# Attention steps in pairs: two behind the fourth and two behind the eighth k of a unit, instead of one behind every second k

## The chip, the cores and the metric

One Trainium2 chip, one of its cores. The time is that of one execution of the kernel on the device, in microseconds (us). Five engines work side by side, each with its own list of instructions that it works off in order: TensorE (PE in the profile; its weight loads are PEld), VectorE (DVE), ScalarE (ACT), GpSimd (POOL) and SyncE (SP), which here only starts DMAs. They wait for each other by semaphores alone.

## The reference

One layer of a decoder on 512 tokens of width 1024, all in float32:

```
h = RMSNorm(x);  proj = h @ w_in            # columns: A attention | B gated recurrence | C attention
ya = dilated sliding-window softmax attention, 6 heads of 64, with relative-position bias
yb = HGRN2 gated linear recurrence, 4 heads
yc = block-sparse softmax attention, 6 heads of 64, with bias
x += concat(ya, yb, yc) @ w_out
x += (silu(g) * v) @ w_down,  g, v = causal depthwise conv of RMSNorm(x) @ w_up
x += sigmoid(RMSNorm(x) @ w_pg) * (p @ w_pe);  out = RMSNorm(x)
```

The change touches only the order in which the twelve heads of ya and yc are worked off beside `h @ w_in`. At 512 tokens both kinds of attention are plain causal attention with a table of biases: per head softmax(q k^T + bias) v.

## The kernel before

Every weight matrix is worked off in *units*: a unit is 128 output columns (eight k of 128 rows each). For each k TensorE does three products of 512 columns (`products`, lines 570 to 572: high part by high part, high by low, low by high), because each float32 operand is split in two parts. Units 0 to 29 are `w_in`; 12 to 29 are, three by three, q, k and v of one pair of heads: unit 12+3p is q, 13+3p is k, 14+3p is v of pair p. Units 30 and 31 are the first two of `w_out` (`PROJ` is 30).

While TensorE works on unit u (slot u), the other engines treat the result of unit u-1 and prepare the weights of unit u+2:

- VectorE: `take` (L1425, or L1452 for q) moves the accumulator of u-1 out of its bank, after the unit's last product; `split_lo` (L1370) makes the low part of the weights of u+2, in slots 19 to 28 behind the first attention step of the slot; `split_piece` (L1503 for q; L1507 and L1508 for k) makes the parts of q and k, one head behind the second step and one behind the third.
- ScalarE: `split_hi` (L985) makes the high part of the weights of u+2 at the start of the slot, `split_piece` the high parts of q and k.

The attention itself is cut in 48 steps (`STEPS`): a step is one head and one tile of 128 queries, tile 3 (512 keys) first, then 2, 1, 0, two heads in turn, so eight steps make a pair of heads. The work is hung behind the products of TensorE as 52 *ticks*, four in each slot from 19 to 31. Tick m (`tick`, L715 to 721) is on TensorE: the transposes of step m-4 (`step_turn`, L693, one for each 128 keys), at every eighth tick (m = 12, 20, 28, 36, 44, the first of slots 22, 24, 26, 28, 30) the 40 products with the values (`values_of_pair`, L710), and the scores of step m (`step_score`, L679 and L681). Between the engines a step runs so: scores (PE), `step_logits` with the bias and the row's extreme (DVE L1593), exponential (ACT L1120), `step_invert` (DVE L1599, put behind the logits of the step after), scaling (POOL L1910), transposes (PE L693), copy out (`step_keep`, ACT L1128). The transposes of step n wait for the scaling of step n and for the copy of step n-2 (two banks, `turned[0]` and `turned[1]`); the scores of step n wait for the logits of step n-2; the logits of n wait for the transposes of n-5.

`tick_places` names the k of a slot behind which its four ticks stand. The values of a pair go through one of these banks as well: in the slot behind a v unit (21, 24, 27 and 30), behind the third product group (k = 2, `values_place`), TensorE transposes them (`turn_values`, L665). That waits until VectorE has taken the accumulator of the v unit (`wait_taken`), and until the copies of the steps transposed so far are done (L659 to 661, by `ticks_before_values`). VectorE then copies them (`keep_values`, L1582), and the next transposes of an even step wait for that (L690). `ticks_before_values` counts the ticks that stand at or ahead of k = 2, and VectorE places `keep_values` in its own list by it (L1622, L1637): behind the step that it counts.

VectorE also does `keep_mixed` (L1603, L1605) in the first step of slots 22, 24, 26 and 28, and `b_mix` (L1569 to L1573) of the recurrence behind the fourth step of slots 21 and 22. In slot 29 the k of the last pair is taken and split ahead of the steps, and so is `split_lo` of unit 31.

Of the kernel before, what the change touches and what calls it, by code (L numbers as in the profile page):

```python
# [88 lines left out]
PROJ = len(UNITS)  # L89
# [78 lines left out]

def tick_places(slot):

    return {PROJ - 1: (4, 5, 6, 7), PROJ: (1, 3, 4, 6), PROJ + 1: (0, 1, 2, 3)}.get(slot, (1, 3, 5, 7))


LAST_VALUES = 4
# [14 lines left out]
def ticks_before_values(slot):  # L189

    here = sum(k <= values_place(slot) for k in tick_places(slot)) if slot in TICK_SLOTS else 0
    return TT * sum(s < slot for s in TICK_SLOTS) + here
# [79 lines left out]
def build(nc, a, out):  # L272
    bias_dram = nc.dram_tensor("bias_table", [HEADS, TABLE], F32, kind="Internal").ap()
    with ExitStack() as ctx:
# [287 lines left out]
        def _(pe):  # L562
# [161 lines left out]
            def mixers(slot, k):  # L724
                for at, batch in batches_in(slot):
                    if k == at:
                        if batch[0] == 0:
                            wait_taken(pe, WIDE - 1)
                        for n in batch:
                            b_round(n)  # L730
                if slot == B_OUT_SLOT:
                    if k == 2:
                        b_values(0)
                        b_values(1)
                if slot == B_OUT_SLOT + 1 and k == 2:
                    b_norm_sum(0)
                if slot == B_OUT_SLOT + 1 and k == 5:
                    b_norm_sum(1)
                for at, m in zip(tick_places(slot), ticks_in(slot)):
                    if k == at:  # L740
                        tick(m)
                if slot == TICK_SLOTS[-1] and k == LAST_VALUES:
                    values_of_pair(PAIRS - 1)
                if slot - 1 in V_UNITS and k == values_place(slot):
                    turn_values(slot - 1)
# [1213 lines left out]
```

How the kernel before makes its waits and increments, by code:

```python
        def wait_taken(eng, group, rnd=0):  # L435
            kind, index, _ = GROUPS[group]
            if kind == "x":
                eng.wait_ge(x_ready, index - KT + 1)
            else:
                eng.wait_ge(acc_taken, rnd * UP_ROUND + sum(g[0] != "x" for g in GROUPS[:group + 1]))
# [37 lines left out]
        def decayed(eng, n, done):  # L479
            level, pair = n // 2, n % 2
            eng.wait_ge(b_scored, n - 1)
            if level == 1:
                eng.wait_ge(f_ready, B_HEADS)
                ins = eng.tensor_tensor(b_q[:, pair, :], b_q[:, pair, :], b_f[:, pair, :], ALU.mult)
            else:
                if level >= 3:
                    eng.wait_ge(tot_ready, level - 2)
                s = 1 << (level - 2)
                if level < LEVELS:
                    both = kq_of(pair, [[2048 + s, 2], [2 * s, 512 // s], [1, s]])
                    total = tot_of(level - 2, pair, (1, [[-1, 2], [2, 512 // s], [0, s]]))
                else:
                    both = kq_of(pair, [[2048 + 3 * s, 2], [SEQ, 2], [1, s]])
                    total = tot_of(level - 2, pair, (1, [[1, 2], [4, 2], [0, s]]))
                ins = eng.tensor_tensor(both, both, total, ALU.mult)
            ins.then_inc(done, 1)
# [11 lines left out]
        @block.sync  # L509
# [33 lines left out]
                load_unit(u)  # L543
                if u == DOWN + RAW:
                    sp.wait_ge(prod_ready, FT)
                    sp.dma_start(p_rows, a["p"][0, 0].rearrange("(t p) c -> p t c", p=P)).then_inc(p_in, 16)
```

## Time and profile before

| what | value |
|---|---|
| time, median of 3 runs | 729.57 us (729.42 to 729.65) |
| the profiled execution's own time | 729.35 us |
| its span, first to last instruction | 727.5 us |
| granted TensorE clock, mean | 0.996 |
| PE busy | 716.3 us (98%) |
| DVE busy | 445.0 us (61%) |
| ACT busy | 312.7 us (43%) |
| POOL busy | 136.3 us (19%) |
| DMA, mean | 95 GB/s |

Busy is the time in which an engine had an instruction under way. The chain that ended last, followed back from the end, is 97% PE. Ends of matmuls are modelled and overlap the next one's start, so for PE the distance from start to start is what counts.

### The profile page before, as it was taken

Reading aid. Unit: us, or ns where it says so; the run is one execution under the profiler, and the core shown is the slowest. Engines: PE = TensorE matmul, PEld = TensorE weight load, DVE = VectorE, ACT = ScalarE, POOL = GpSimd, SP = SyncE. Lnnn points to the kernel's source line nnn. Section 1 sums busy time; section 2 is a strip of 40 time slices with the busy share of each in tenths; the row PEclk is TensorE's granted clock in tenths of the full one; section 3 lists DMA queues with packets and bytes.
Section 4 is the critical chain, followed back from the end, with each engine's and each line's share of the span. In section 5 each row is a group of like instructions: output and inputs, shape, how many; then the busy total and the mean of one; then the engine's idle time right before and its main releaser. Section 6 shows DMA issues by size and latency. Waiting matters only on the chain.

```text
span 727.5 us, 10542 instructions
## 1 busy us (share of the span) xinstructions
PE 716.3 (98%) x3939; PEld 590.7 (81%) x3939; DVE 445.0 (61%) x718; ACT 312.7 (43%) x508; POOL 136.3 (19%) x106
## 2 busy tenths in 40 slices
PE   9999999999999999999999999999999999999995
PEld 6778888887888888888888888888888888888884
DVE  4675578487856736577767767767763233234546
ACT  5692223366666644443334334334332222225734
POOL 1015232045665512210110110110110000000002
PEclk9999999999999999999999999999999999999998
DMA  8523222313222204333333233233316323323302
GB/s 270 145 71 106 59 67 76 106 52 103 83 84 76 85 18 123 92 103 100 88 109 94 86 110 92 87 112 90 90 47 188 109 79 109 101 88 115 88 0 117
DMA packets 117426, 69.44 MB, mean 95 GB/s; under 512 B 2819, under 2 KB 112595, under 8 KB 117387
## 3 DMA queue, kind: packets, MB, share of 16 engines
q1 hardware_dynamic: 115374, 65.45, 30.3%
q10 hardware_dynamic: 2012, 3.46, 1.5%
q8 instruction: 26, 0.43, 0.2%
q14 instruction: 14, 0.11, 0.1%
HBM read 66.77 MB, written 2.13 MB: 95 GB/s over the span
## 4 chain that ended last, share of the span: by engine, by line
PE 97%; DVE 1%; ACT 0%; issue 0%; DVEq 0%; ACTq 0%
PE bank L570 26%; PE bank L572 26%; PE bank L571 26%; PE bank L915 2%; PE bank L913 2%; PE bank L914 2%; PE bank L611 2%; PE bank L710 2%; PE bank L693 2%; PE bank L679 1%; PE bank L681 1%; PE bank L645 1%; PE bank L751 1%; PE bank L665 1%; PE bank L925 0%; PE bank L628 0%
## 5 line engine op out<-in xcount | busy, mean ns | idle before, releaser
L570 PE MATMUL bank<-h_hi,w_hi 128*128 128x512 f32 x582 | 231.1, 397 | 0.2 <-DVE scratch L1425 0.2
L572 PE MATMUL bank<-h_hi,w_lo 128*128 128x512 f32 x582 | 227.1, 390 | 0.0
L571 PE MATMUL bank<-h_lo,w_hi 128*128 128x512 f32 x582 | 226.9, 390 | 0.0
L985 ACT ACTIVATE w_hi<-raw 128x1024 fp32r<-128x1024 f32 (+1 forms) x104 | 108.0, 1039 | 264.0 <-PE bank L572 255.9
L1370 DVE TENSOR_TENSOR w_lo<-raw,w_hi 128x1024 fp32r<-128x1024 f32 (+1 forms) x104 | 127.8, 1229 | 89.4 <-ACT w_hi L985 89.4
L570 PEld LDWEIGHTS bank<-h_hi,w_hi 128*128 128x128 f32 x582 | 109.3, 188 | 23.8 <-issue 2.3
L572 PEld LDWEIGHTS bank<-h_hi,w_lo 128*128 128x128 f32 x582 | 109.2, 188 | 23.2
L571 PEld LDWEIGHTS bank<-h_lo,w_hi 128*128 128x128 f32 x582 | 109.4, 188 | 21.3 <-issue 0.5
L1910 POOL TENSOR_SCALAR probs<-probs,row_inv 128x512 f32<-128x512 f32 (+3 forms) x48 | 63.4, 1326 | 73.7 <-DVE row_inv L1599 73.5
L570 PE MATMUL bank<-act_hi,w_hi 128*128 128x512 f32 x176 | 68.6, 390 | 0.0
L572 PE MATMUL bank<-act_hi,w_lo 128*128 128x512 f32 x176 | 68.5, 389 | 0.0
L571 PE MATMUL bank<-act_lo,w_hi 128*128 128x512 f32 x176 | 68.5, 389 | 0.0
L1918 POOL TENSOR_TENSOR conv_v<-conv_g,conv_v 128x512 f32<-128x512 f32 x22 | 28.3, 1288 | 213.3 <-DVE conv_v L1494 213.3
L1425 DVE TENSOR_TENSOR scratch<-bank,r_row 128x512 f32<-128x512 f32 x54 | 37.2, 690 | 44.5 <-PE bank L572 43.1
L572 PEld LDWEIGHTS bank<-act_hi,w_lo 128*128 128x128 f32 x176 | 33.0, 188 | 6.8
L570 PEld LDWEIGHTS bank<-act_hi,w_hi 128*128 128x128 f32 x176 | 33.0, 188 | 6.8
L571 PEld LDWEIGHTS bank<-act_lo,w_hi 128*128 128x128 f32 x176 | 33.0, 188 | 6.8
L1593 DVE CUSTOM_DVE_ANT_0 probs<-bank,bias 128x512 f32<-128x512 f32 (+3 forms) x48 | 23.2, 487 | 23.6 <-PE bank L681 21.2
L1120 ACT ACTIVATE probs<-probs,row_min 128x512 f32<-128x512 f32 (+3 forms) x48 | 27.0, 562 | 24.0 <-DVE row_min L1593 23.8
L990 ACT ACTIVATE h_hi<-x_t,vec_cols 128x512 fp32r<-128x512 f32 x16 | 11.6, 724 | 51.6 <-DVE x_t L1460 51.6
L1933 POOL TENSOR_TENSOR y_rows<-y_rows,conv_v 128x512 f32<-128x512 f32 x1 | 1.3, 1295 | 171.5 <-ACT scratch L1317 171.5
L1128 ACT ACTIVATE probs_t<-bank 128x512 f32<-128x512 f32 (+3 forms) x48 | 20.7, 431 | 17.4 <-PE bank L710 8.7
(249 smaller groups left out, 976.5 us busy)
## 6 DMA issues: line engine op xcount, KB each, us to landing
raw<-in_w_up SPq DMA_DIRECT2D x44, 512.0 KB, 3.7
raw<-in_w_in SPq DMA_DIRECT2D x26, 512.0 KB, 3.8
raw<-in_w_down SPq DMA_DIRECT2D x16, 512.0 KB, 3.4
raw<-in_w_out SPq DMA_DIRECT2D x8, 512.0 KB, 3.4
raw<-in_w_pg SPq DMA_DIRECT2D x8, 512.0 KB, 3.7
bias<-bias_table ACTq DMA_DIRECT2D x6, 512.0 KB, 3.5
raw<-in_w_down SPq DMA_DIRECT2D x8, 384.0 KB, 3.1
x_rows<-in_x SPq DMA_DIRECT2D x4, 512.0 KB, 5.2
```

The source lines that it names most:

```text
L570: pe.matmul(bank, hi, x_hi, start=first, stop=False)
L571: pe.matmul(bank, hi, x_lo, start=False, stop=False)
L572: return pe.matmul(bank, lo, x_hi, start=False, stop=last)
L611: mm = pe.matmul(bank[half * HEAD:(half + 1) * HEAD, c * HEAD:(c + 1) * HEAD], keys[:, at:at + HEAD], queries[:, at:at + HEAD], start=True ...
L985: act.activation(w_hi[:, u % SPLIT, 0:nk * ncol], raw[:, u % RAW, 0:nk * ncol], ACT.Copy)\
L1120: act.activation(probs[:, n % PROBS, 0:keys], probs[:, n % PROBS, 0:keys], ACT.Exp, scale=-1.0, bias=row_min[:, n:n + 1], accum_out=row_su ...
L1128: act.activation(probs_t[:, turned_at(n):turned_at(n) + keys], turned[n % 2][:, 0:keys], ACT.Copy).then_inc(probs_t_ready, 1)
L1370: dve.tensor_tensor(w_lo[:, u % SPLIT, 0:nk * ncol], raw[:, u % RAW, 0:nk * ncol], w_hi[:, u % SPLIT, 0:nk * ncol].bitcast(F32), ALU.subtr ...
L1425: return dve.tensor_tensor(out, bank, r_row[:, :], ALU.mult)
L1593: dve.tensor_tensor_reduce(out=probs[:, n % PROBS, 0:keys], in0=score[n % 2][:, 0:keys], in1=bias[:, pair % 2, head % 2, SEQ - keys:SEQ], ...
L1910: pool.tensor_scalar(probs[:, n % PROBS, 0:keys], probs[:, n % PROBS, 0:keys], row_inv[:, n:n + 1], None, ALU.mult)\
L1918: pool.tensor_tensor(conv_v[:, j % 3, :], conv_g[:, j % 3, :], conv_v[:, j % 3, :], ALU.mult).then_inc(prod_ready, 1)
```

## The change

`tick_places` gives (3, 3, 7, 7) in place of (1, 3, 5, 7) for every slot but 29, 30 and 31: in slots 19 to 28 the first two ticks stand together behind k = 3 and the other two behind k = 7. The places of slots 29 to 31 stay.

```
 def tick_places(slot):
 
-    return {PROJ - 1: (4, 5, 6, 7), PROJ: (1, 3, 4, 6), PROJ + 1: (0, 1, 2, 3)}.get(slot, (1, 3, 5, 7))
+    return {PROJ - 1: (4, 5, 6, 7), PROJ: (1, 3, 4, 6), PROJ + 1: (0, 1, 2, 3)}.get(slot, (3, 3, 7, 7))
```

The number of instructions on each engine stays the same. `ticks_before_values` follows: in slots 21, 24 and 27 no tick stands at or ahead of k = 2 any more, so `turn_values` comes ahead of the slot's first tick on TensorE, waits for one copy fewer, and `keep_values` comes ahead of the slot's first logits on VectorE.

## Rows read from the trace of the kernel before

**Rows 1.** Windows, slots 19 to 31: busy us of PE, PEld, DVE, ACT, POOL; clock; DMA.
```profile
148.00:264.00 116.00, 115.25 (x775) 95.87 (x774) 80.47 (x218) 71.39 (x174) 63.42 (x48) 1.00 0.24 74
```

**Rows 2.** Timeline of PE, slot 23: start us, duration us, instruction.
```profile
182.66 0.49 PE L693 MATMUL bank<-square,probs 128*128 128x128 f32 x3
...
183.16 0.45 PE L570 MATMUL bank<-h_hi,w_hi 128*128 128x512 f32 x1
...
184.59 0.38 PE L693 MATMUL bank<-square,probs 128*128 128x128 f32 x2
...
185.27 0.40 PE L570 MATMUL bank<-h_hi,w_hi 128*128 128x512 f32 x1
...
188.73 0.27 PE L693 MATMUL bank<-square,probs 128*128 128x128 f32 x1
...
189.19 0.39 PE L570 MATMUL bank<-h_hi,w_hi 128*128 128x512 f32 x1
```

**Rows 3.** Timeline of PE, slot 24.
```profile
192.42 0.60 PE L693 MATMUL bank<-square,probs 128*128 128x128 f32 x4
...
195.62 0.40 PE L570 MATMUL bank<-h_hi,w_hi 128*128 128x512 f32 x1
...
196.32 0.60 PE L665 MATMUL bank<-square,sumsq 128*128 128x128 f32 x4
196.68 0.48 PE L570 MATMUL bank<-h_hi,w_hi 128*128 128x512 f32 x1
...
197.45 0.60 PE L693 MATMUL bank<-square,probs 128*128 128x128 f32 x4
...
198.12 0.40 PE L570 MATMUL bank<-h_hi,w_hi 128*128 128x512 f32 x1
```

**Rows 4.** Timeline of DVE, slot 24, the logits of tick 20.
```profile
195.82 0.42 DVE L1593 CUSTOM_DVE_ANT_0 probs<-bank,bias 128x256 f32<-128x256 f32 x1 [2.26 <-PE bank L681]
```

**Rows 5.** Timeline of PE, slot 21, the values' transposes.
```profile
167.18 0.63 PE L665 MATMUL bank<-square,sumsq 128*128 128x128 f32 x4 [0.76 <-issue]
```

**Rows 6.** Timeline of ACT, slot 21.
```profile
166.72 0.36 ACT L1128 ACTIVATE probs_t<-bank 128x256 f32<-128x256 f32 x1
```

**Rows 7.** Timeline of DVE, slot 21, the take of unit 20.
```profile
165.33 0.67 DVE L1425 TENSOR_TENSOR sumsq<-bank,r_row 128x512 f32<-128x512 f32 x1
```

**Rows 8.** Timelines of PE and DVE, slot 30: the values' transposes and copy.
```profile
252.25 0.60 PE L665 MATMUL bank<-square,sumsq 128*128 128x128 f32 x4
```
```profile
252.89 0.69 DVE L1582 COPY v_tok<-bank 128x512 f32<-128x512 f32 x1 [0.62 <-PE bank L665]
```

**Rows 9.** Timeline of DVE, slots 22 to 24: b_mix, logits 16, take of unit 23.
```profile
183.65 0.67 DVE L1569 TENSOR_TENSOR scratch<-scratch,b_gate 128x512 f32<-128x512 f32 x1
...
186.08 0.68 DVE L1593 CUSTOM_DVE_ANT_0 probs<-bank,bias 128x512 f32<-128x512 f32 x1
...
192.89 0.67 DVE L1425 TENSOR_TENSOR sumsq<-bank,r_row 128x512 f32<-128x512 f32 x1
```

**Rows 10.** Timeline of DVE, slots 26 and 27: logits 28, take of unit 26.
```profile
214.60 0.42 DVE L1593 CUSTOM_DVE_ANT_0 probs<-bank,bias 128x256 f32<-128x256 f32 x1 [3.36 <-PE bank L681]
...
221.25 0.67 DVE L1425 TENSOR_TENSOR sumsq<-bank,r_row 128x512 f32<-128x512 f32 x1
```

**Rows 11.** Timeline of DVE, slots 28 and 29: logits 36, q, logits 39, k, logits 40.
```profile
233.45 0.42 DVE L1593 CUSTOM_DVE_ANT_0 probs<-bank,bias 128x256 f32<-128x256 f32 x1 [3.37 <-PE bank L681]
...
238.07 0.69 DVE L1503 TENSOR_TENSOR q_both<-scratch,q_both 64x512 fp32r<-64x512 f32 x1
...
239.31 0.29 DVE L1593 CUSTOM_DVE_ANT_0 probs<-bank,bias 128x128 f32<-128x128 f32 x1 [0.56 <-PE bank L681]
...
241.43 0.68 DVE L1508 TENSOR_TENSOR k_lo<-scratch,k_both 64x512 fp32r<-64x512 f32 x1
...
244.53 0.67 DVE L1593 CUSTOM_DVE_ANT_0 probs<-bank,bias 128x512 f32<-128x512 f32 x1
```

**Rows 12.** The line L1508: count, duration in ns min/median/max, first and last start.
```profile
L1508 DVE TENSOR_TENSOR k_lo<-scratch,k_both x12: 682/770/1071, 110.5 to 242.6; 64x512 fp32r<-64x512 f32 x12
```

## The prediction

> **What bounds the kernel now.** I began with the engines' busy times and the chain of waits (TensorE nearly alone in both), then went to the windows of the stage that the change touches, and last to the timelines of TensorE and VectorE there. The windows show TensorE busy 115.25 of 116.00 us in slots 19 to 31, at the full clock, and VectorE 80.47 us, ScalarE 71.39, GpSimd 63.42 [rows 1]. So TensorE sets the pace, and a change of order can do two things only: alter what a tick costs on TensorE, or make TensorE wait. The missing 0.75 us is one wait, in slot 21 [rows 5].
>
> **The clock of the stage.** From start to start a tick with three transposes and 128 keys (B) takes 0.50 us, one with two transposes and 512 keys (C) 0.68, one with one transpose and 384 keys (D) 0.46 [rows 2]; four transposes and 256 keys (A) take 0.67, and the same with the 40 value products (V) 3.20 [rows 3]. A k of products is 0.695 us: from 185.27 to 188.73 lie four k and one C, (3.46 - 0.68) / 4 [rows 2]. Three k are 2.08 us, four are 2.78. Odd slots hold C C D D, even slots from 22 on V A B B (20: A A B B). VectorE begins the logits 0.20 us after the tick has ended on TensorE (195.62 to 195.82 [rows 3, 4]).
>
> **1. The ticks themselves.** The same 40 ticks, the same instructions; only what stands beside them changes. 20 times scores are now followed by transposes and not by products. The trace has no such pair. The k behind the values' transposes took 0.77 (196.68 to 197.45 [rows 3]) against 0.695, so a return from narrow work to the products costs at most some 0.07 us; 20 returns fewer are -1.4 us, and if the transposes behind scores cost the same once more, +1.4 us. I take 0, in the middle, since the narrow instruction's own slot stays.
>
> **2. Scores, transposes, copies.** Pairs leave half a slot (four k and two ticks, 3.7 to 4.1 us) between groups. The second scores of a group wait for logits of the group before; the transposes of an odd step wait for a scaling whose reciprocal VectorE now issues behind the logits of the next group. By my working of the queues each of these is done 0.5 us or more ahead of its use in slots 19 to 28, so 0. Without that cover it costs up to 0.7 us per group (rival 3). The bias loads and the weight loads (each waits, through a ring of three, for a low part) are triggered about two k later, 1.4 us, with more than a unit until use: 0; were it bare, it would be 1.4 us once, since the shift is constant.
>
> **3. The values' transposes: the main term.** They stand at k = 2 of slots 21, 24 and 27 and need the take of the v unit. The take comes in VectorE's list behind everything of the slot before. So far the first tick lay ahead of it; now nothing does, and VectorE gets two scores at k = 7 at once, with the pieces of k between them.
>
> Slot 24. In slot 23 VectorE ran from logits 16 (186.08) to the end of take 23 (192.89 + 0.67 = 193.56) almost without a gap: 7.48 us [rows 9]. From the start of tick 16 the logits start after 0.68 + 0.20, and the take ends at 8.36. TensorE is at the values' transposes after C C, four k, D D, three k: 1.36 + 2.78 + 0.92 + 2.08 = 7.14. Late by 1.22; plus 0.05 for the semaphore. Is VectorE in time for logits 16? In slot 22, counted from tick 12: logits at 3.40, then low part, keep_mixed, logits, piece, logits, piece as in slot 28 (238.07 + 0.69 - 233.45 = 5.31 [rows 11]), logits 15 0.30, b_mix and take 186.08 - 183.65 = 2.43 [rows 9]: 11.44, against scores 16 at 3.20 + 0.67 + 2.78 + 1.05 + 2.78 + 0.68 + 0.20 = 11.36. 0.1 late. Together 1.4 us.
>
> Slot 27. In slot 26 VectorE ran from logits 28 (214.60) to the end of take 26 (221.92): 7.32 us [rows 10]. From the start of tick 28: 3.20 + 0.20 + 7.32 = 10.72. TensorE: 3.20 + 0.67 + 2.78 + 1.05 + 2.08 = 9.78. With the semaphore 1.0 us.
>
> Behind each of the two comes a second wait. The transposes of the slot's first tick need the values' copy, which ends 252.89 + 0.69 - 252.25 = 1.33 us after the values' transposes began, so 1.38 for TensorE [rows 8]; on TensorE only 1.13 lie between (196.32 to 197.45 [rows 3]). 0.25 us each. Before, three k and a tick lay between.
>
> Slot 21. The wait of 0.76 us there is labelled issue, but ended when ScalarE's copy of the tick just before did (166.72 + 0.36, TensorE at 167.18 [rows 5, 6]); this copy is no longer waited for. VectorE was the slow one from slot 19 on (b_norm), so its take still ends at 166.00 [rows 7]. TensorE was through with k = 2 and tick 8 at 167.18 - 0.76 = 166.42, without tick 8 at 165.74. So the transposes start at 166.05, the first tick at 166.05 + 1.38 = 167.43, the second at 168.11; before it was 167.18 + 1.13 = 168.31. -0.2 us. In slot 27 a like wait of under 0.1 goes.
>
> **4. Slot 29.** Its places stay, but VectorE comes into it later. From the start of tick 36: logits 36 at 3.40, the chain of 5.31 [rows 11], so logits 39 at 8.71; then take 28, ScalarE's high part, k_lo of head 0. Before, that last ended 241.43 + 0.68 - 239.31 = 2.80 us after logits 39 began [rows 11]: now 11.56 with the semaphore. TensorE would have its scores 40 at 3.20 + 0.67 + 2.78 + 1.05 + 3.48 + 0.13 = 11.31: 0.25 us. Logits 40 end 244.53 + 0.67 - 239.31 = 5.89 after logits 39 start: 14.65 with the semaphore; scores 42 would stand at 7.70 + 4.87 + 2 x 0.68 + 0.1 = 14.0. Late by 0.6 in all, the 0.25 within it. I take 0.6.
>
> **Sum.** -0.2 + (1.4 + 0.25) + (1.0 + 0.25 - 0.1) + 0.6 = +3.2 us. TensorE has no slack behind the stage, so it stays. 729.35 + 3.2 = 732.55 for the profiled execution, which stood 0.22 under the median: 732.8 us.
>
> **The row and the rule.** k_lo takes 0.68 us at its shortest and 1.07 at its longest [rows 12]; the long ones lie beside a scaling on GpSimd, and the chain of 7.48 us has two of them. The pairs move the scalings, but each still starts behind a reciprocal directly ahead of these pieces, so I keep the measured chains. The Trainium skill, page "SBUF — State Buffer", section "SBUF: two separate sides", says that VectorE and GpSimd share one port pair under an exclusive lock, which an instruction of VectorE with two SBUF inputs needs, and that whoever starts first holds it to its end. By that rule, were the scalings moved clear of both pieces, slot 24 would wait 0.8 us less and the sum would be 2.4; nearly a full overlap in both stays my case, and the trace's spread agrees with the rule.
>
> **Rivals.**
> - **1. VectorE arrives in time.** My chains would be over 1 us too long, because some work in them was stretched by waiting that pairs remove. Then only the copy waits and slot 29 are left: -0.2 + 0.25 + 0.25 - 0.1 + 0.6 = +0.8, 730.4 us. For it: VectorE is busy for only 69% of the stage. Against: the two chains ran without idle time between their ends.
> - **2. Faster: the return to the products is what costs.** If each of the 20 returns saved is worth the whole 0.07 us of part 1 and the takes are in time as in rival 1, the wait of slot 21 is gone whole: -1.4 - 0.7 = -2.1, 727.5 us. It decides once VectorE is 1.3 us earlier in slots 23 and 26. Against: the same arithmetic as for rival 1, and nothing in the trace shows a gain for the order of narrow instructions.
> - **3. Waits in every group.** The reciprocal of an odd step now stands behind the next group's logits, so the scaling has half a slot. With VectorE 1.5 us late at a group, TensorE waits some 0.7 us at its second tick; at five groups +3.5 on top, 736.3 us. For it: VectorE's list has almost no gap in slots 19 to 20 and 23. Against: in even slots it idles 2 to 3 us during the value products.
>
> **How the numbers follow.** My case 0.70 (its own range 731.3 to 734.3, by the +-1.4 of part 1), rival 1 0.11, rival 2 0.05, rival 3 0.14. The range 730.6 to 735.4 leaves out rival 2, most of rival 1 and the upper half of rival 3, under 2 in 10. 0.2%, 1.46 us, is about what can be told from no change: faster 0.05 (rival 2), same 0.12 (rival 1 and a little of mine), slower 0.83.
>
> **What would show it.** In the timeline of TensorE after: idle ahead of L665 of about 1.4 us in slot 24, 1.0 in slot 27 and 0.3 in slot 21, each ending with a take on VectorE (L1425); behind each a wait of 0.25 at L693 for the copy L1582; in slot 29 waits at L679 of 0.2 to 0.4; C C in one group 1.36 us long (part 1). The prediction is wrong if the takes of units 23 and 26 end ahead of TensorE's third k, or if waits at L693 for GpSimd's scaling appear in many slots.

## The result, and the profile after

The changed kernel takes 733.71 us (median of 5 runs, 733.38 to 733.88), the kernel before 729.57 (5 runs): the ratio is 1.0056, with a 95% interval of 1.0042 to 1.0070. Forecast were 732.8 us, in a range of 730.6 to 735.4. It is slower, as forecast, and the loss is 4.1 us in place of the 3.2 of the sum.

The page of the changed kernel, the parts that changed: the busy times of the engines, and the shares of the chain that ended last. Its profiled execution took 733.88 us.

```profile
span 732.1 us, 10542 instructions
...
PE 718.0 (98%) x3939; PEld 592.1 (81%) x3939; DVE 445.3 (61%) x718; ACT 311.2 (43%) x508; POOL 136.8 (19%) x106
...
PE 92%; DVE 5%; issue 2%; ACT 1%; DVEq 0%; ACTq 0%
```

The number of instructions is the same and every engine's busy time is the same within 2 us. What changed is the chain: it now runs for 5% of the span over VectorE, where before it was TensorE alone but for 3%. TensorE waits, and the head of its list of waits (engine, line, for whom: us in total, times, longest) says where:

```profile
PE bank L665 <- DVE sumsq L1425: 2.9, 3, 1.4
PE bank L751 <- DVE q_both L1364: 1.5, 1, 1.5
PE bank L693 <- DVE v_tok L1582: 0.6, 3, 0.2
PE bank L570 <- DVE scratch L1425: 0.2, 1, 0.2
PE bank L679 <- issue: 0.2, 1, 0.2
```

The first and third lines are the change: three waits of the values' transposes for a take, and three of the next transposes for the values' copy. L751 is the opening, within 0.1 us the same as before. The windows of the stage show the same sum; its row is four us wider than the one in [rows 1], and TensorE is busy for 116.17 of 120.00 us where it was for 115.25 of 116.00:

```profile
148.00:268.00 120.00, 116.17 (x771) 96.21 (x771) 81.21 (x218) 70.58 (x175) 64.01 (x48) 1.00 0.24 71
```

The clock is still 1.00 there. The timeline of TensorE around the three places (start, duration, instruction, idle before it):

```profile
166.67 0.66 PE L665 MATMUL bank<-square,sumsq 128*128 128x128 f32 x4 [0.65 <-DVE sumsq L1425]
...
168.21 0.41 PE L693 MATMUL bank<-square,probs 128*128 128x128 f32 x2 [0.18 <-DVE v_tok L1582]
...
193.34 0.39 PE L572 MATMUL bank<-h_hi,w_lo 128*128 128x512 f32 x1
195.16 0.66 PE L665 MATMUL bank<-square,sumsq 128*128 128x128 f32 x4 [1.44 <-DVE sumsq L1425]
195.58 0.47 PE L570 MATMUL bank<-h_hi,w_hi 128*128 128x512 f32 x1
...
196.70 0.63 PE L693 MATMUL bank<-square,probs 128*128 128x128 f32 x4 [0.19 <-DVE v_tok L1582]
...
225.73 0.66 PE L665 MATMUL bank<-square,sumsq 128*128 128x128 f32 x4 [0.81 <-DVE sumsq L1425]
...
227.26 0.41 PE L693 MATMUL bank<-square,probs 128*128 128x128 f32 x2 [0.18 <-DVE v_tok L1582]
```

These answer to [rows 3, 5]: in slot 24 the values' transposes came without idle time and now come after 1.44 us of it. From start to start the wait is longer, 195.16 - (193.34 + 0.23) = 1.59 us, because the row of a product is 0.39 us long while the next one starts 0.23 us behind it. VectorE's timeline in slots 23 and 24 shows why; it is the list of which [rows 9] show the ends:

```profile
187.62 0.68 DVE L1593 CUSTOM_DVE_ANT_0 probs<-bank,bias 128x512 f32<-128x512 f32 x1
...
188.30 1.21 DVE L1370 TENSOR_TENSOR w_lo<-raw,w_hi 128x1024 fp32r<-128x1024 f32 x1
189.43 0.69 DVE L1593 CUSTOM_DVE_ANT_0 probs<-bank,bias 128x512 f32<-128x512 f32 x1
...
190.68 1.06 DVE L1508 TENSOR_TENSOR k_lo<-scratch,k_both 64x512 fp32r<-64x512 f32 x1
191.67 0.54 DVE L1593 CUSTOM_DVE_ANT_0 probs<-bank,bias 128x384 f32<-128x384 f32 x1
...
192.78 1.07 DVE L1508 TENSOR_TENSOR k_lo<-scratch,k_both 64x512 fp32r<-64x512 f32 x1
193.88 0.56 DVE L1593 CUSTOM_DVE_ANT_0 probs<-bank,bias 128x384 f32<-128x384 f32 x1
...
194.44 0.67 DVE L1425 TENSOR_TENSOR sumsq<-bank,r_row 128x512 f32<-128x512 f32 x1
195.86 0.69 DVE L1582 COPY v_tok<-bank 128x512 f32<-128x512 f32 x1 [0.75 <-PE bank L665]
```

No row from 187.62 to the take that ends at 195.11 has idle time before it: 7.49 us, and TensorE starts its transposes at 195.16, 0.05 later. Then the copy: it ends at 195.86 + 0.69 = 196.55, and TensorE starts tick 20's transposes 0.15 later, at 196.70.

In slot 29, TensorE again: the scores of ticks 40, 41, 42 and 43.

```profile
246.89 0.47 PE L679 MATMUL bank<-k_both,q_both 128*128 128x512 f32 x1 [0.23 <-issue]
...
248.26 0.48 PE L679 MATMUL bank<-k_both,q_both 128*128 128x512 f32 x1
...
249.94 0.44 PE L679 MATMUL bank<-k_both,q_both 128*128 128x384 f32 x1
...
251.21 0.42 PE L679 MATMUL bank<-k_both,q_both 128*128 128x384 f32 x1
```

For the first of these waits the profile names no engine ("issue"), and for the one at tick 42 TensorE's rows show no idle time at all; its weight load there (PEld) has it, with VectorE's logits (`row_min`) as the releaser:

```profile
249.94 0.19 PEld L679 LDWEIGHTS bank<-k_both,q_both 128*128 128x128 f32 x1 [0.51 <-DVE row_min L1593]
```

VectorE's rows stand right ahead of both, the low part of k, which ends at 246.78, and logits 40, which end at 249.88:

```profile
243.86 0.29 DVE L1593 CUSTOM_DVE_ANT_0 probs<-bank,bias 128x128 f32<-128x128 f32 x1
...
244.18 0.17 DVE L1599 RECIPROCAL row_inv<-row_sum 128x1 f32<-128x1 f32 x1
244.26 0.69 DVE L1425 TENSOR_TENSOR scratch<-bank,r_row 128x512 f32<-128x512 f32 x1
...
246.10 0.68 DVE L1508 TENSOR_TENSOR k_lo<-scratch,k_both 64x512 fp32r<-64x512 f32 x1
...
249.21 0.67 DVE L1593 CUSTOM_DVE_ANT_0 probs<-bank,bias 128x512 f32<-128x512 f32 x1
```

**A table of where it is lost.** Idle time reported against modelled ends is short of what is lost from start to start. So here are the starts of the scores (L679) against the kernel before, each kernel set to zero at its b_values (L645, 132.47 before, 133.08 after), which lies ahead of all that changed; the 0.6 us between these two arose in the opening, which both kernels have in common. Worked out from the timelines of TensorE; in us, + is later. e5_early_pairs is left out, since most of its ticks stand at other k. Tick 7 is the last of slot 20, 11 of slot 21, 19 of 23, 23 of 24, 31 of 26, 35 of 27, 39 of 28; 40 to 43 are slot 29.

| kernel | 3 | 7 | 11 | 19 | 23 | 31 | 35 | 39 | 40 | 42 | 43 | 47 |
|---|---|---|---|---|---|---|---|---|---|---|---|---|
| changed | -0.20 | -0.33 | -0.02 | -0.12 | +1.84 | +1.75 | +3.09 | +3.06 | +3.56 | +3.96 | +4.06 | +4.06 |
| e1_values5 | -0.20 | -0.33 | -1.09 | -1.21 | -0.81 | -0.90 | -0.79 | -0.87 | -0.36 | +0.05 | +0.14 | +0.14 |
| e2_values5_28 | -0.21 | -0.33 | -1.10 | -1.19 | -0.79 | -0.88 | -0.78 | -0.77 | -0.72 | -0.73 | -0.74 | -0.75 |
| e3_first_pair | -0.02 | -0.12 | -0.02 | -0.05 | +1.89 | +1.88 | +3.19 | +3.18 | +3.66 | +4.07 | +4.16 | +4.18 |
| e4_last_pair | -0.20 | -0.02 | -0.01 | -0.09 | -0.13 | -0.19 | +0.51 | +0.46 | +0.56 | +0.96 | +1.06 | +1.08 |
| e6_28_only | 0.00 | 0.00 | +0.01 | 0.00 | 0.00 | 0.00 | 0.00 | -0.02 | +0.47 | +0.87 | +0.97 | +0.97 |
| e7_mixed | -0.21 | -0.33 | -1.09 | -1.22 | -1.23 | -1.33 | -1.22 | -1.24 | -1.24 | -1.24 | -1.25 | -1.24 |
| e8_values1 | -0.21 | -0.33 | +0.28 | +0.20 | +2.46 | +2.36 | +3.99 | +3.93 | +4.42 | +4.83 | +4.93 | +4.93 |

The line of the changed kernel: slots 19 and 20 gain 0.33, slot 21 gives 0.31 of it back, slot 24 costs 1.96 (from -0.12), slot 27 1.34, slot 29 1.00, and between them 0.22 are gained in small steps. In slot 21 VectorE fixes when TensorE may go on, so what TensorE had gained ahead of it is only waited away. The sum is +4.06 us, which is the difference of the medians, 4.14, within its uncertainty.

### The profile page after: what moved, and what is told of

It reads as the page before. It is cut to its first block, busy times and chain, and to the rows that moved or that the text cites. A ratio compares the mean times of both kernels' runs of the same rounds, so it can differ in the third digit from the quotient of the medians.

```text
span 732.1 us, 10542 instructions
## 1 busy us (share of the span) xinstructions
PE 718.0 (98%) x3939; PEld 592.1 (81%) x3939; DVE 445.3 (61%) x718; ACT 311.2 (43%) x508; POOL 136.8 (19%) x106
## 4 chain that ended last, share of the span: by engine, by line
PE 92%; DVE 5%; issue 2%; ACT 1%; DVEq 0%; ACTq 0%
PE bank L570 25%; PE bank L571 24%; PE bank L572 24%; PE bank L913 2%; PE bank L915 2%; PE bank L914 2%; PE bank L611 2%; PE bank L710 2%; PE bank L693 1%; DVE probs L1593 1%; PE bank L679 1%; DVE w_lo L1370 1%; PE bank L681 1%; PE bank L762 1%; DVE k_lo L1508 1%
```

## The experiments

Two theories were set against each other. *Order*: the pairs themselves are harmless; the loss is that the values' transposes now stand ahead of the slot's first tick and wait for a take that is late in VectorE's list, and, by itself, that VectorE comes late into slot 29. *Pairs*: scores handed to VectorE two at a time starve TensorE. All the kernels compute the whole layer, and each was timed against the kernel before (its median was 729.70 us beside e1, e3, e4 and e6, and 729.65 beside e2, e5, e7 and e8). The diffs are against the changed kernel.

**e1_values5.** The pairs stay, the values go behind the first pair.

```
 def values_place(slot):
-    return 2
+    return 5 if slot in (21, 24, 27) else 2
```

> The pairs as in the changed kernel, but in slots 21, 24 and 27 the values' transposes stand behind k = 5, two k behind the first pair, in place of k = 2, ahead of it. Theory (order): what was lost is that the values' transposes wait for a take that VectorE reaches late, and that the first tick waits for the values' copy. Both then go: in slot 24 2.0 us, in slot 27 1.4, in slot 21 1.0; slot 29 keeps its 1.0. So 733.7 - 4.4 = 729.3 us. Rival (pairs starve TensorE in themselves, by two scores at once): under 1 us of it comes back, 732.7 or more.

Measured: 729.88 us (11 runs), ratio 1.0002 (0.9993 to 1.0011). The loss is gone. All three waits for a take are out of its list of waits:

```profile
PE bank L751 <- DVE q_both L1364: 1.5, 1, 1.5
PE bank L693 <- DVE v_tok L1582: 0.3, 1, 0.3
PE bank L679 <- issue: 0.2, 1, 0.2
...
PE bank L679 <- DVE row_min L1593: 0.2, 1, 0.2
```

The second line was not expected: in slot 24 VectorE has the low part and keep_mixed ahead of the values' copy, and tick 22 waits for it; from tick 19 to 23 this costs 0.40 us, and that is most of the 0.6 us by which the forecast was missed. 3.8 of the 4.1 us come back by moving the values' transposes alone. That includes 0.8 us that the kernel before lost too: slot 21 gains 0.76 (-0.33 to -1.09), since the old wait of [rows 5] is gone as well. Order is borne out, pairs refuted as the main cause.

**e3_first_pair and e4_last_pair.** One half of the change at a time; the last argument of the line in `tick_places` (`...` stands for the rest of it):

```
-    ...get(slot, (3, 3, 7, 7))
+    ...get(slot, (3, 3, 5, 7))      # e3_first_pair
+    ...get(slot, (1, 3, 7, 7))      # e4_last_pair
```

> Places (3, 3, 5, 7): only the first two ticks stand together, the other two as before. Theory (order): VectorE's list from the first logits of slot 23 to the take of unit 23 runs without a gap whether the third score comes at k = 5 or k = 7, so the waits in slots 24 and 27 stay within 0.2 us (2.0 and 1.4 us); slot 29 loses its 1.0, since VectorE gets the scores of tick 38 earlier. 732.7 us. Rival (the pair behind k = 7, handed to VectorE at once, makes the take late): the waits in slots 24 and 27 fall to under 0.5 us each, about 730.3 us.

> Places (1, 3, 7, 7): only the last two ticks stand together; the slot's first tick lies ahead of the values' transposes again. Theory (order): no wait for a take in slots 21, 24 and 27, by the first tick in between (0.7 or 3.2 us), though the take is as late as in the changed kernel; slot 21 has the old wait for ScalarE's copy, 0.9 us; slot 29 has its wait of 1.0. 729.6 + 1.0 - 0.3 = 730.3 us. Rival (the pair behind k = 7 is what costs): the waits in slots 24 and 27 stay at 1 us or more each, 732.5 us.

Measured: e3 734.10 us (5 runs), ratio 1.0061 (1.0048 to 1.0075); e4 730.77 us (11 runs), ratio 1.0015 (1.0005 to 1.0024). e3 keeps the whole loss with its third score at k = 5: 1.35 us idle in slot 24, 0.79 in slot 27. So the two scores at k = 7 do not make the take late; VectorE's list does, from the first logits on. The timeline of TensorE in e3:

```profile
194.82 0.66 PE L665 MATMUL bank<-square,sumsq 128*128 128x128 f32 x4 [1.35 <-DVE sumsq L1425]
...
225.47 0.66 PE L665 MATMUL bank<-square,sumsq 128*128 128x128 f32 x4 [0.79 <-DVE sumsq L1425]
```

My expectation for e3, 732.7 us, was 1.4 us too low, and wrong in one part: slot 29 kept its loss of 1.0 us although tick 38 stood at k = 5 again. The other 0.4 us was not explained; by the table e3 ends 0.12 behind the changed kernel. e4 has no wait for a take, as expected, but 0.7 us in slot 27 that I had not foreseen. ScalarE's timeline in e4:

```profile
222.25 0.40 ACT L1120 ACTIVATE probs<-probs,row_min 128x128 f32<-128x128 f32 x1 [0.88 <-DVE row_min L1593]
...
222.65 1.04 ACT L985 ACTIVATE w_hi<-raw 128x1024 fp32r<-128x1024 f32 x1
223.60 0.36 ACT L1128 ACTIVATE probs_t<-bank 128x256 f32<-128x256 f32 x1
```

VectorE has logits 31 later, so ScalarE's exponential, so the high part of the weights behind it, and so the copy of tick 32, for which the values' transposes at 224.06 waited. It is the wait of slot 21 in [rows 5, 6] at a second place. In slot 29 e4 loses 0.6 us (0.46 to 1.06), only 0.1 of it at tick 40. VectorE's timeline there:

```profile
239.68 0.29 DVE L1593 CUSTOM_DVE_ANT_0 probs<-bank,bias 128x128 f32<-128x128 f32 x1 [1.21 <-PE bank L681]
...
242.92 0.68 DVE L1508 TENSOR_TENSOR k_lo<-scratch,k_both 64x512 fp32r<-64x512 f32 x1
...
246.03 0.67 DVE L1593 CUSTOM_DVE_ANT_0 probs<-bank,bias 128x512 f32<-128x512 f32 x1
```

Here VectorE stands idle for 1.21 us until TensorE has the scores of tick 38, which are at k = 7. From there its list runs to the low part of k (243.60; scores 40 start at 243.71) and to logits 40 (246.70; scores 42 start at 246.76).

**e6_28_only.** Only slot 28 has pairs.

```
-    return {PROJ - 1: (4, 5, 6, 7), PROJ: ...}.get(slot, (3, 3, 7, 7))
+    return {PROJ - 1: (4, 5, 6, 7), PROJ - 2: (3, 3, 7, 7), PROJ: ...}.get(slot, (1, 3, 5, 7))
```

> The kernel before with the places (3, 3, 7, 7) in slot 28 alone. Theory (slot 29 by itself): VectorE takes the logits of step 39 0.9 us later against TensorE than before, because it has those of step 38 and a piece of q ahead of them, and so TensorE waits 0.5 us at the scores of tick 40 and 0.4 more at those of tick 42: 729.6 + 1.0 = 730.6 us. Rival (the lateness is inherited from slots 19 to 27): no wait above 0.2 us in slot 29, 729.6 us.

Measured: 730.73 us (11 runs), ratio 1.0016 (1.0007 to 1.0025). In the table the kernel is level with the one before until tick 39, then loses 0.49 at tick 40 and stands at 0.97 by tick 43, as the changed kernel loses 0.50 and 1.00. The loss of slot 29 is slot 28's alone.

**e2_values5_28.** e1, with slot 28 back as it was (`PROJ - 2: (1, 3, 5, 7)` added to `tick_places`).

> As the kernel with the values' transposes behind k = 5, and slot 28 back at places (1, 3, 5, 7). Theory: slot 29 loses its 1.0 us and nothing else changes: 729.9 - 1.0 = 728.9 us, some 0.8 faster than before. Rival (the lateness of VectorE in slot 29 comes from all the pairs ahead): under 0.3 us comes back.

Measured: 728.79 us (11 runs), ratio 0.9989 (0.9980 to 0.9998). The 1.0 us comes back: -0.87 at tick 39 of e1 becomes +0.14, that of e2 stays at -0.77 to -0.75.

**e8_values1.** The suspected wait made longer: `values_place` returns 1 for slots 21, 24 and 27.

> The changed kernel with the values' transposes of slots 21, 24 and 27 one k earlier still, behind k = 1. Theory: the end of the take is fixed by VectorE's list, so TensorE's wait for it grows by the whole 0.7 us in each slot (2.1, 1.5 and 1.3 us of idle), the transposes start when they did, but two k now lie behind them in place of one, so the wait for the copy (0.2) goes and 0.3 us are lost in each of the three: 733.7 + 0.8 = 734.5 us. Rival (TensorE is held by something else that moves along with it): idle ahead of the transposes as in the changed kernel, 733.7 us or less.

Measured: 734.87 us (5 runs), ratio 1.0079 (1.0065 to 1.0093). The timeline of TensorE:

```profile
166.07 0.66 PE L665 MATMUL bank<-square,sumsq 128*128 128x128 f32 x4 [1.34 <-DVE sumsq L1425]
...
194.88 0.66 PE L665 MATMUL bank<-square,sumsq 128*128 128x128 f32 x4 [2.11 <-DVE sumsq L1425]
...
225.75 0.66 PE L665 MATMUL bank<-square,sumsq 128*128 128x128 f32 x4 [1.50 <-DVE sumsq L1425]
```

The idle time grew by 0.69, 0.67 and 0.69 us, one k each time: VectorE holds the end fixed, and the wait that I had suspected is the one that costs. Most of it is not lost, since the k is only worked off afterwards; in the table 0.3 us per slot are.

**e5_early_pairs.** Places (1, 1, 5, 5), and `values_place` 3 in slots 21, 24 and 27.

> Pairs two k earlier, places (1, 1, 5, 5), and the values' transposes behind k = 3 in slots 21, 24 and 27. Theory: the place of the pairs against the end of the unit is what decides, not that they are pairs: VectorE has all scores by k = 5, so neither a take nor slot 29 is late; slot 21's old wait of 0.9 us is gone, but in slot 20 the transposes of step 1 wait up to 0.8 us for the first scalings. 728.7 to 729.5 us. Rival (pairs are bad in themselves): 731 us or more.

Measured: 729.65 us (11 runs), ratio 1.0003 (0.9994 to 1.0012). No take is late and slot 29 is not either: pairs at these places do not cost the 4 us, and the rival's 731 us is refuted. But the forecast of 728.7 to 729.5 was missed by 0.15 us, and the gain of slot 21 is spent. What the list of waits shows for it is slot 20, where tick 4's transposes wait 0.48 us for GpSimd's first scalings, as expected, and a copy in slot 24, which was not. At ticks 40 to 47, which stand where they stood in the kernel before, e5 is at +0.36 by the measure of the table, while the medians are level.

```profile
PE bank L693 <- POOL probs L1910: 0.5, 1, 0.5
PE bank L693 <- DVE v_tok L1582: 0.3, 1, 0.3
```

**e7_mixed.** Pairs but for slots 24 and 28; the values behind k = 5 in slots 21 and 27.

```
-    return {PROJ - 1: (4, 5, 6, 7), PROJ: ...}.get(slot, (3, 3, 7, 7))
+    return {PROJ - 1: (4, 5, 6, 7), 24: (1, 3, 5, 7), PROJ - 2: (1, 3, 5, 7), PROJ: ...}.get(slot, (3, 3, 7, 7))
 def values_place(slot):
-    return 2
+    return 5 if slot in (21, 27) else 2
```

> Pairs (3, 3, 7, 7) except in slots 24 and 28, which stay at (1, 3, 5, 7); the values' transposes behind k = 5 in slots 21 and 27 and as before in slot 24. Theory: no wait for a take or a copy is left, slot 21's old 0.9 us is gone and slot 29 is as before: 728.4 us. Rival (slot 21's wait comes back elsewhere, or one is left): 729.4 us or more.

Measured: 728.07 us (11 runs), ratio 0.9983 (0.9974 to 0.9992): the fastest of all, 1.6 us under the kernel before, and 5.6 under the changed one, which is from another series of runs. The table has 1.24 of the 1.6 us, as the two profiled executions do (729.35 and 728.08 us). The windows of the stage:

```profile
148.00:264.00 116.00, 115.99 (x780) 97.27 (x779) 81.59 (x219) 70.49 (x174) 64.05 (x48) 1.00 0.24 74
```

TensorE has 0.01 us of idle time left in it; the 0.75 of [rows 1] are gone.

## Why the prediction was right, point by point

**What bounds.** TensorE with no slack: right. A delay in slot 24 is there to the end of the stage in every line of the table.

**1. The ticks themselves (0 taken, within +-1.4).** A small gain. The first group of slot 23, two ticks of kind C, took 1.37 us (186.50 to 187.87), against 1.36. With a last pair the slots between the waits move by -0.02 to -0.06 each (ticks 23 to 31 of the changed kernel -0.09, of e4 -0.06), with only the first ticks paired by next to nothing (e3: -0.01). The bound was far too wide; the whole is an estimated 0.2 to 0.4 us over the slots 21 to 28. Another 0.33 us in slots 19 and 20 are no property of pairs: I had assumed that the kernel before had no wait there. Its weight loads waited 0.3 us for logits in slot 19 and 0.3 for a scaling in slot 20; the changed kernel shows neither wait. The rows of the kernel before:

```profile
153.23 0.19 PEld L679 LDWEIGHTS bank<-k_both,q_both 128*128 128x128 f32 x1 [0.33 <-DVE row_min L1593]
...
156.83 0.42 PEld L693 LDWEIGHTS bank<-square,probs 128*128 128x128 f32 x4 [0.29 <-POOL probs L1910]
```

**2. Scores, transposes, copies (0).** Right for TensorE in slots 19 to 28: no such wait in the changed kernel, and rival 3 fell. But the pairs did bring one short wait to VectorE that the sum has at nothing. Behind the logits of a pair's second step VectorE takes the reciprocal of the first, and that step's exponential is not done yet: at the end of slot 28 the sum of the exponential (ScalarE, the row below) is there at 244.14 and the reciprocal starts at 244.18, 0.10 later than it could; at the end of slot 22 it is the same 0.10. In the kernel before there was no idle time at either place. In slot 27, where the wait is longer, the profile names the releaser (second row). This term comes back in parts 3 and 4.

```profile
243.96 0.18 ACT L1120 ACTIVATION_READ_ACCUMULATOR probs<-probs,row_min 128x1 f32 x1
```
```profile
233.43 0.16 DVE L1599 RECIPROCAL row_inv<-row_sum 128x1 f32<-128x1 f32 x1 [0.24 <-ACT probs L1120]
```

**3. The values' transposes.** The mechanism and all six waits were right, each at its place and with its releaser. The sizes:

- VectorE's list in slot 23: 7.48 us forecast, 7.49 measured. The wait for the take in slot 24: 1.4 forecast, from start to start, and 1.59 measured (1.44 shown as idle). The list was right, its start was not: VectorE came to logits 16 1.12 us after tick 16 had begun (186.50 to 187.62), not 0.98, and 0.10 of that is the reciprocal of part 2. TensorE was at the transposes after 7.07 us, not 7.14.
- The wait for the take in slot 27: 1.0 forecast, 0.97 from start to start (0.81 shown). The list was 7.32 us, as forecast. In slot 21 the idle time was 0.65 and not 0.3, because TensorE came there earlier; the take still ended when forecast (0.6 us later in this execution, by the opening).
- The copy: TensorE free 1.38 us after the transposes began was forecast; 1.54 was measured (195.16 to 196.70). Here the mis-sized term is what a wait costs beside its length. Behind a wait the values' transposes are followed by the next product after 0.42 us (195.16 to 195.58), not 0.36 as in [rows 3]; VectorE starts the copy 0.70 after them and not 0.64 as in [rows 8]; and TensorE resumes 0.15 after the copy's end, not 0.05.
- So slot 24 cost 1.96 in place of 1.65, and slot 27 1.34 in place of 1.15 (1.25 less the 0.1 that goes). Slots 19 to 21 together stand at -0.02 against a forecast of -0.2, and the same 0.16 at the copy is what is missing.

**4. Slot 29 (0.6 forecast, 1.0 measured).** Right in place and kind, and the largest miss. The chain of 5.31 us was 5.34, so VectorE came as late as forecast; TensorE lost 0.50 in place of 0.25 at tick 40 and 0.40 more at tick 42. Of the 0.25 missing at tick 40, 0.12 is the chain from logits 39 to the end of k_lo, 2.92 us (243.86 to 246.10 + 0.68) and not 2.80, nearly all of it the 0.10 of the reciprocal of part 2; 0.06 is that TensorE started 0.11 behind it, not 0.05; the rest is 0.03 in the chain of 5.34 and as much in TensorE's arrival. That slot 29 loses the same with tick 38 at k = 5 (e3) I had not foreseen. With the first tick at k = 3 VectorE's list in slot 28 starts two k later whatever comes behind it, and from logits 36 to logits 39 it has no gap in which to catch up (5.34 us in e3 as well). With the first tick at k = 1 (e4) it has the gap, and what makes it late is the pair at k = 7, for whose first scores it waits. So either half of the change is enough for a loss there: 1.0 us with the first pair, 0.6 with the last.

**Sum.** +3.2 forecast, +4.06 in the trace: 0.3 and 0.2 in slots 24 and 27, 0.2 in slot 21 (with slots 19 and 20 counted there), 0.4 in slot 29, less 0.22 for the pairs.

**The row and the rule.** The two k_lo in the chain took 1.06 and 1.07 us, as before [rows 12]; the scalings stayed beside them, so the variant with 2.4 us did not arise. That the spread agrees with the rule holds in part only: the first k_lo ran from 190.68 to 191.74 and ended ahead of the scaling that had begun before it, at 192.08. It was 0.38 us longer than the shortest, and was not held to the scaling's end (spans of GpSimd are rough). GpSimd's row in slot 23:

```profile
190.29 1.79 POOL L1910 TENSOR_SCALAR probs<-probs,row_inv 128x512 f32<-128x512 f32 x1 [0.31 <-DVE row_inv L1599]
```

**Rivals 1 and 2.** VectorE did not arrive in time. That the waits decide and not the pairs is what e1, e2 and e7 show: with the values' transposes elsewhere the pairs end level with the kernel before (e1), and 0.1 to 0.2% ahead of it where slot 28 has none (e2, e7). Of the 1.24 us of e7, 0.76 are slot 21's old wait (ticks 7 to 11), 0.33 slots 19 and 20, and only the rest the pairs' own; so rival 2 had the sign such a kernel can have, but not the reason.

## What to carry to other kernels

When a piece of work is moved within a list, look for what is placed by counting it: here one line moved two ticks of each slot, and the values' transposes, which nobody moved, changed sides with one of them and lost the cover of up to 3.2 us. The price of such a step is the gap between two sums, the other engine's list from its last idle moment to the releasing instruction, and the waiting engine's own work up to the wait; two lists read off the trace before held within 0.03 us (7.48 against 7.49, 5.31 against 5.34). Where the change closes a gap in the list, look for what used to be done in it: the reciprocal that found its exponential unfinished made a third list 0.1 us longer (2.92 against 2.80). And the waits for a copy cost some 0.16 us more here than the two lists alone give.

## What the runs showed of the hardware that was not expected

Behind a wait TensorE takes up its work more slowly than the same rows without one. After the waits in slots 21, 24 and 27 the four transposes and the product behind them were 0.41 to 0.42 us apart, against 0.36 without a wait [rows 3]. After the wait for the copy TensorE began 0.14 to 0.15 us after the copy had ended, and after the take 0.05. At tick 42 of slot 29, too, the step behind the wait lost another 0.10 us (from +3.96 at tick 42 to +4.06 at tick 43) with no wait shown. What makes it was not tested. The 1.44 us of idle time against 1.59 by starts in slot 24 is not of this kind: it comes from how the profile ends a product's row.
